# Single instead of double buffers for gathered tokens, their transposes and expert outputs, and 42 instead of 39 slots for expert weights

## Chip, cores and metric

The kernel runs on one core of a Trainium2 chip. The metric is the device time of one execution in microseconds (us); less is better. Three executions of the kernel before took 685.22, 686.05 and 686.43 us, the median being 686.05.

## What is computed

One layer of an encoder on 512 tokens of 1024 channels, in float32: RMSNorm, two attention branches, gates and an output projection; then a mixture of 32 experts, a final RMSNorm. The change touches only the experts. Cut to what matters:

```python
def hier_moe(h, w_rg, b_rg, w_re, b_re, w_g, w_u, w_d):
    """Top-1 group then top-2 experts within the group; experts are SwiGLU MLPs."""
    ...
    for gi in range(N_GROUPS):          # 4 groups of 8 experts, D = 1024, EXPERT_FF = 256
        hg = jax.nn.silu(jnp.einsum('nd,edf->nef', t, w_g[gi])) * jnp.einsum('nd,edf->nef', t, w_u[gi])
        hg = hg * combine[:, gi, :, None].astype(hg.dtype)
        out = out + jnp.einsum('nef,efd->nd', hg, w_d[gi])
    return out.reshape(b, s, d)
...
        x = x + hier_moe(h2, ...)
    return rmsnorm(x, final_norm_g)
```

All weights of all 32 experts are read, 3 MB an expert; a token uses two of them.

## The kernel before

**Stages.** Attention, gates and projections run first, with weights in 50 pieces (raw_pre, split into w_hi and w_lo). Behind the last piece the router computes logits for all tokens (its last product increments lgT_ps), DVE works out which token goes where, and PE, ACT, DVE, POOL and SP work through the experts. At the end POOL gathers the experts' outputs for each token (y_g), DVE adds them to x with their weights, and the final norm follows.

**Routing.** A long chain on DVE (L824 to L922) with small products on PE in between. It first writes gidx, the rows to gather (L870, map_ok 1), and ends with row_i, the places of the outputs, and ctl, the number of spare chunks (L922, route_ok). A map for spare chunks (more than 48 tokens for one expert) is multiplied on PE by spare_map() from oh_sl and ohc and copied by DVE at L938, which increments map_ok for the second time. The loop over spare chunks has no turn with these inputs. The one-hot tiles oh_sl and ohc lie in rt2 (24 to 32 KB of each partition).

**Pairs of experts.** 16 pairs p, each of expert p in the upper and expert 16 + p in the lower 64 rows. For each pair: POOL gathers up to 48 token rows for each expert from HBM into xg (L397, an indirect DMA that waits for its turn of the buffer: xt_ps, the transposes that read it); PE transposes xg into banks 4 and 5 (tokens_T, L1214) and ACT copies them to xT (L593); PE multiplies gate and up (gate_up, 32 matrix products of 128x512, and after each quarter moe_used rises by 2); ACT takes the sigmoid (L599), DVE the two products (L928, L930); PE transposes hid (hid_T, L1236), DVE copies hidT (L935); PE multiplies down (down, 16 products, moe_used by 2 after each half); ACT (L604) and DVE (L941) copy the result to y_sb, and ACT stores it to y_d (L608). The order on PE is written out: tokens_T(0), and then for each p: gate_up(p), for p = 0 spare_map(), tokens_T(p + 1), hid_T(p), down(p). On DVE, swiglu(0), the copy of hidT(0) and then L938 follow each other. xg, xT and y_sb have two buffers each, used in turn.

**Weights of the experts.** 192 transfers n of 512 KB each (L319, issued by SP), 12 to a pair, in the order of pair, k, expert: k = 0 to 3 are gate and up, k = 4 and 5 down. They land in a ring of RAW = 39 slots of 4 KB of each partition, raw[n % RAW]. The slots lie where earlier stages' tiles were, so in the first turn of the ring SP waits before some n until the memory is free. SP works through its queue in order, so a wait holds back all that is behind it. From n = RAW on each waits for the products that read the slot before (moe_used). The waits that matter here, in the kernel before:

```python
                if n == 32:
                    sp.wait_ge(h_ok, 2 * NT)
                    ...
                    sp.wait_ge(lgT_ps, 1)
                if n == 33:
                    sp.wait_ge(h2_st, 16 * NT)
                if n == 37:
                    sp.wait_ge(route_ok, 1)
                if n >= RAW:
                    sp.wait_ge(moe_used, (n - RAW) // 2 * 2 + 2)
```

h2_st says that the normed tokens are stored to HBM, from where xg is gathered.

Of the kernel before, what the change touches and what calls it, by code (L numbers as in the profile page):

```python
# [6 lines left out]
P = 128  # L7
D = 1024
# [33 lines left out]
def build(nc, x_in, pre_w, moe_w, gains, w_router, b_router, b_gate, t5_table, relpos, sinks, cst_in, onehot_in, out):  # L42
# [8 lines left out]
    with ExitStack() as ctx:  # L51
# [7 lines left out]
        def sem(name):  # L59
# [43 lines left out]
        h2 = at("h2", [P, NT, D], f32, Z + 0)  # L103
        rt = at("rt", [P, 2048], f32, Z + 16)
        rt2 = at("rt2", [P, 2048], f32, 24)
        xg = at("xg", [P, 2, D], f32, 16)
        y_sb = at("y_sb", [P, 2, D], f32, 24)
        xT = at("xT", [P, 2, KT, P], f32, 32)
        sg = at("sg", [P, FF], f32, 40)
        hid = at("hid", [P, FF], f32, 41)  # L110
        hidT = at("hidT", [P, 2, P], f32, 42)
        dump1 = at("dump1", [P, D], f32, Z + 20)
        y_g = at("y_g", [P, 2, NT, D], f32, Z + 36)

        raw_pre = [at(f"raw_pre{s}", [P, 1024], f32, raw0 + 4 * s) for s in range(SPLIT)]
        slot_kb = ([Z + 68 + 4 * n for n in range(9)] + [Z + 36 + 4 * n for n in range(8)]
                   + [Z + 24 + 4 * n for n in range(2)] + [raw0 + 4 * n for n in range(4)]
                   + [Z + 32] + [48 + 4 * n for n in range(8)] + [44]
                   + [Z + 4 * n for n in range(4)] + [Z + 16, Z + 20])
        RAW = len(slot_kb)  # L120
        TWOS = (RAW + 1) // 2
        raw = [at(f"raw{j}", [P, 1024], f32, kb) for j, kb in enumerate(slot_kb)]
# [116 lines left out]
        def _(sp):  # L239
# [56 lines left out]
            for n, (p, g, k) in enumerate(order):  # L296
                if n == 0:
                    sp.wait_ge(gate_add, 16)
                if n == 9:
                    sp.wait_ge(pe_steps, STEPS * P_OUT)  # L300
                if n == 17:
                    sp.wait_ge(merge_ok, 8)
                if 19 <= n < 23:
                    sp.wait_ge(lo_done, PRE - 3 + [(PRE - 4 + m) % SPLIT for m in range(4)].index(n - 19))
                if n == 23:
                    sp.wait_ge(wr_lo_ok, 1)
                if n == 24:
                    sp.wait_ge(pe_steps, STEPS * PRE)
                if n == 32:
                    sp.wait_ge(h_ok, 2 * NT)  # L310
                    sp.dma_start(gain[:, :], gains[2].partition_broadcast(P)).then_inc(gain_in, 16)
                    sp.wait_ge(lgT_ps, 1)
                if n == 33:
                    sp.wait_ge(h2_st, 16 * NT)
                if n == 37:
                    sp.wait_ge(route_ok, 1)
                if n >= RAW:
                    sp.wait_ge(moe_used, (n - RAW) // 2 * 2 + 2)
                sp.dma_start(raw[n % RAW][:, :], moe_w[NP * g + p, k]).then_inc(raw_in[n // 2 % TWOS], 16)  # L319
# [18 lines left out]
        def _(pool):  # L338
# [46 lines left out]
            rstd_of(1)  # L385

            pool.wait_ge(lgT_ps, 1)
            pool.memset(xg[:, :, :], 0.0).then_inc(xg_zero, 1)

            pool.wait_ge(map_ok, 1)  # L390
            pool.wait_ge(h2_st, 16 * NT)

            pool.wait_ge(xg_zero, 1)
            for p in range(NP):
                if p >= 2:
                    pool.wait_ge(xt_ps, p - 1)
                pool.indirect_dma_start(out=xg[:, p % 2, :], out_offset=None, in_=h2_d,  # L397
                                        in_offset=bass.IndirectOffsetOnAxis(ap=gidx[:, p:p + 1], axis=0),
                                        bounds_check=S - 1, oob_is_err=False).then_inc(xg_in[p % 2], 16)

# [17 lines left out]
            with pool.If(nov > 0):  # L418
                with pool.Fori(0, nov) as v:
                    pool.sem_inc(ov_go, 1)  # L420
                    pool.tensor_copy(gidx_ov, map_ov[:, bass.ds(v, 1)]).then_inc(ov_gi, 1)
                    wait_apart(pool, pool_seen, ov_gi, v + 1)
                    pool.indirect_dma_start(out=xg[0:SL, 0, :], out_offset=None, in_=h2_d,
                                            in_offset=bass.IndirectOffsetOnAxis(ap=gidx_ov, axis=0),
                                            bounds_check=S - 1, oob_is_err=False).then_inc(ov_x, 16)
# [12 lines left out]
        def _(act):  # L438
# [151 lines left out]
            def xt_evac(p):  # L590
                act.wait_ge(xt_ps, p + 1)
                for h in range(2):
                    ins = act.activation(xT[:, p % 2, 4 * h:4 * h + 4, :], bank[4 + h][:, :].rearrange("p (k q) -> p k q", k=4), ACT.Copy)  # L593
                ins.then_inc(xt_ok, 1)

            def sigmoid(p):
# [3 lines left out]

            def y_out(p):
                act.wait_ge(moe_used, PP * p + PP)
                stored(act, p % 2, p // 2)
                act.activation(y_sb[:, p % 2, 0:512], bank[6], ACT.Copy).then_inc(y_act, 1)  # L604
                act.wait_ge(y_act, p + 1)
                act.wait_ge(y_dve, p + 1)
                for g in range(2):
                    act.dma_start(y_d[(2 * p + g) * CH:(2 * p + g + 1) * CH], y_sb[64 * g:64 * g + CH, p % 2, :]).then_inc(y_st[p % 2], 16)  # L608

            xt_evac(0)  # L610
            for p in range(NP):
# [5 lines left out]
            act.wait_ge(route_ok, 1)  # L617
            nov = act.value_load(ctl[0:1, OVF:OVF + 1], min_val=0, max_val=OVF - 1)
            with act.If(nov > 0):
                stored(act, 0, NP // 2)  # L620
                with act.Fori(0, nov) as v:
                    act.wait_ge(ov_t, v + 1)
                    act.activation(xT[:, 0, :, 0:SL], bank[4][:, :].rearrange("p (k q) -> p k q", k=KT), ACT.Copy).then_inc(ov_xt, 1)
# [3 lines left out]
                    act.activation(y_sb[0:SL, 0, 0:512], bank[6][0:SL, :], ACT.Copy).then_inc(ov_ya, 1)  # L627
                    act.wait_ge(ov_ya, v + 1)
                    wait_apart(act, act_seen, ov_yd, v + 1)
                    act.dma_start(y_d[bass.ds((v + NE) * CH, CH)], y_sb[0:CH, 0, :]).then_inc(ov_st, 16)  # L630

            for i in range(NT):
                act.wait_ge(comb, NT + i + 1)
# [4 lines left out]
        def _(dve):  # L638
# [305 lines left out]
            with dve.If(nov > 0):  # L944
                stored(dve, 0, NP // 2)
                with dve.Fori(0, nov) as v:
                    dve.wait_ge(ov_sig, v + 1)
                    dve.tensor_tensor(hid[0:SL, :], bank[0][0:SL, 0:FF], sg[0:SL, :], ALU.mult).then_inc(ov_sil, 1)
                    dve.wait_ge(ov_sil, v + 1)
                    dve.tensor_tensor(hid[0:SL, :], bank[0][0:SL, FF:2 * FF], hid[0:SL, :], ALU.mult).then_inc(ov_hid, 1)  # L950
                    dve.wait_ge(ov_ht, v + 1)
                    dve.tensor_copy(hidT[:, :, 0:SL], bank[3][:, 0:2 * SL].rearrange("p (f q) -> p f q", f=2)).then_inc(ov_hT, 1)
                    dve.wait_ge(ov_y, v + 1)
                    dve.tensor_copy(y_sb[0:SL, 0, 512:1024], bank[7][0:SL, :]).then_inc(ov_yd, 1)


            dve.wait_ge(gain_in, 48)
# [21 lines left out]
        def _(pe):  # L979
# [230 lines left out]
            def tokens_T(p):  # L1210
                ge(pe, xt_ok, p)
                pe.wait_ge(xg_in[p % 2], 16 * (p // 2 + 1))
                for k in range(KT):
                    ins = pe.transpose(bank[4 + k // 4][:, k % 4 * P:(k % 4 + 1) * P], xg[:, p % 2, k * P:(k + 1) * P], ident)  # L1214
                ins.then_inc(xt_ps, 1)

            def gate_up(p):
# [4 lines left out]
                for q in range(4):  # L1222
                    landed(pe, raw_of(p, 0, q))
                    for kk in range(2):
                        kt = 2 * q + kk
                        for g in range(2):
                            r = slice(SL * g, SL * g + SL)
                            ins = mm(bank[p % 2][r, :], xT[:, p % 2, kt, r], raw[raw_of(p, g, q) % RAW][:, 512 * kk:512 * kk + 512],
                                     kt == 0, kt == KT - 1)
                    ins.then_inc(moe_used, 2)  # L1230

# [39 lines left out]
            with pe.If(nov > 0):  # L1271
                pe.wait_ge(y_act, NP)
                pe.wait_ge(y_dve, NP)
                with pe.Fori(0, nov) as v:
                    wait_apart(pe, pe_seen, ov_x, v * 16 + 16)
                    for k in range(KT):
                        ins = pe.transpose(bank[4][:, k * SL:(k + 1) * SL], xg[0:SL, 0, k * P:(k + 1) * P], ident[0:SL, 0:SL])
                    ins.then_inc(ov_t, 1)
                    pe.wait_ge(ov_xt, v + 1)
                    wait_apart(pe, pe_seen, ov_w, v * (16 * EP) + 16 * EP)  # L1280
                    for kt in range(KT):
                        ins = mm(bank[0][0:SL, :], xT[:, 0, kt, 0:SL], raw[kt // 2][:, 512 * (kt % 2):512 * (kt % 2) + 512], kt == 0, kt == KT - 1)
# [90 lines left out]
```

## Time and profile before

| | before |
|---|---|
| median of three runs | 686.05 us |
| the profiled execution, its own time | 685.07 us |
| its span, first to last instruction | 683.2 us |
| PE, PEld busy | 582.7, 362.4 us |
| DVE, ACT, POOL busy | 246.6, 212.3, 52.5 us |
| moved by DMA | 161.13 MB, 236 GB/s over the span |

Times within the execution are microseconds from the start of the span. PE is TensorE's products, PEld its weight loads, DVE VectorE, ACT ScalarE, POOL GpSimd, SP SyncE, and L319 is line 319 of the kernel before. A "DMA share" is the mean busy share of the 16 DMA engines. The trace gives h2_d and h_d one name, h_d. In the chain of work that ended last, "DMA raw<-moe_w" is the time from the issue of a transfer to its landing, with the transfers queued before it.

### The profile page before, as it was taken

The page shows a single profiled execution, that of the slowest core. Times are in us where ns is not written, and L with a number is a line of the kernel's source. Part 1 is how long each engine was busy: PE and PEld are TensorE (multiplying, and loading weights), DVE is VectorE, ACT ScalarE, POOL GpSimd, SP SyncE. Part 2 cuts the span into 40 slices and gives each one's busy share as a digit, 9 for nine tenths or more (in the row PEclk, how much of TensorE's full clock was granted, in tenths as well). Part 3 has the DMA queues.
Part 4 walks back from the last instruction along what each step waited for, and adds up shares of the span by engine and source line. Part 5 has one row for each costly group of instructions (what it writes and reads, how often), then busy time and mean ns, then how long its engine had stood idle before and what let it go on. Part 6 is the DMA issues. An engine that isn't in the chain of part 4 may idle for free.

```text
span 683.2 us, 8112 instructions
## 1 busy us (share of the span) xinstructions
PE 582.7 (85%) x2912; PEld 362.4 (53%) x2912; DVE 246.6 (36%) x580; ACT 212.3 (31%) x448; POOL 52.5 (8%) x69
## 2 busy tenths in 40 slices
PE   5999999888889989998989966998998987778730
PEld 3687888555555668877878854333333322222210
DVE  4213222566766644236544456111111111111145
ACT  6304332666555543552121441111111111111102
POOL 3300000000000000000000111001001000000035
PEclk9999999999999999999999985999999999999985
DMA  7696222100011123222479586999999999999956
GB/s 272 198 417 218 92 92 93 63 31 33 32 35 55 36 77 125 92 93 92 146 267 409 213 293 246 373 403 410 409 411 411 409 409 412 410 410 410 403 197 236
DMA packets 47333, 161.13 MB, mean 236 GB/s; under 512 B 6545, under 2 KB 7729, under 8 KB 47298
## 3 DMA queue, kind: packets, MB, share of 16 engines
q1 hardware_dynamic: 39506, 137.07, 52.5%
q0 software_dynamic: 5168, 15.21, 6.1%
q10 hardware_dynamic: 2624, 8.39, 3.1%
q8 instruction: 21, 0.34, 0.2%
q14 instruction: 14, 0.11, 0.0%
HBM read 149.61 MB, written 15.24 MB: 241 GB/s over the span
## 4 chain that ended last, share of the span: by engine, by line
PE 64%; DMA 17%; DVE 7%; ACT 6%; issue 4%; POOL 1%; SPq 0%; ACTq 0%; POOLq 0%; DVEq 0%
PE bank L981 48%; DMA raw<-moe_w 12%; PE wide L981 11%; DMA raw_pre<-pre_w 3%; PE wide L1086 2%; ACT w_hi L448 2%; PE bank L996 1%; ACT sc_a L516 1%; DMA y_g<-y_d,ismall 1%; DVE hidT L935 1%; PE bank L1236 1%; DVE hT_lo L656 1%; DVE hid L928 1%; DVE hid L930 1%; DVE w_lo L650 1%
## 5 line engine op out<-in xcount | busy, mean ns | idle before, releaser
L981 PE MATMUL bank<-raw,xT 128*64 128x512 f32 x512 | 119.3, 607 | 20.1 <-DMA raw<-moe_w 18.9
L650 DVE TENSOR_TENSOR w_lo<-raw_pre,w_hi 128x1024 fp32r<-128x1024 f32 x48 | 58.6, 1225 | 160.9 <-ACT w_hi L448 160.8
L981 PE MATMUL bank<-w_hi,hT_hi 128*128 128x512 f32 x224 | 94.3, 421 | 0.0
L448 ACT ACTIVATE w_hi<-raw_pre 128x1024 fp32r<-128x1024 f32 x50 | 52.7, 1058 | 127.4 <-PE bank L981 92.4
L981 PEld LDWEIGHTS bank<-raw,xT 128*64 128x64 f32 x512 | 35.7, 139 | 100.7 <-issue 64.4
L981 PE MATMUL bank<-w_hi,hT_lo 128*128 128x512 f32 x224 | 88.1, 393 | 0.0
L981 PE MATMUL bank<-w_lo,hT_hi 128*128 128x512 f32 x224 | 88.0, 393 | 0.0
L981 PE MATMUL wide<-raw,hidT 128*64 128x512 f32 x256 | 58.5, 599 | 8.3 <-DVE hidT L935 8.3
L928 DVE TENSOR_TENSOR hid<-bank,sg 128x256 f32<-128x256 f32 x16 | 6.8, 425 | 131.1 <-ACT sg L599 131.1
L981 PEld LDWEIGHTS bank<-w_hi,hT_hi 128*128 128x128 f32 x224 | 42.5, 190 | 18.5 <-issue 10.7
L981 PEld LDWEIGHTS bank<-w_hi,hT_lo 128*128 128x128 f32 x224 | 42.3, 189 | 9.1
L981 PE MATMUL bank<-hT_hi,w_hi 128*128 128x512 f32 x112 | 44.7, 399 | 1.6 <-ACT vaT L483 1.1
L981 PEld LDWEIGHTS bank<-w_lo,hT_hi 128*128 128x128 f32 x224 | 42.5, 190 | 6.3
L599 ACT ACTIVATE sg<-bank 128x256 f32<-128x256 f32 x16 | 6.1, 384 | 126.8 <-PE bank L981 126.8
L981 PE MATMUL bank<-hT_lo,w_hi 128*128 128x512 f32 x112 | 44.3, 395 | 0.0
L981 PE MATMUL bank<-hT_hi,w_lo 128*128 128x512 f32 x112 | 44.1, 394 | 0.0
L981 PEld LDWEIGHTS wide<-raw,hidT 128*64 128x64 f32 x256 | 17.0, 136 | 39.5 <-issue 26.8
L941 DVE COPY y_sb<-wide 128x512 f32<-128x512 f32 x16 | 11.1, 692 | 60.0 <-PE wide L981 60.0
L397 POOL DMA_INDIRECT xg<-h_d,ismall x16 | 16.0, 1000 | 182.4 <-PE bank L1214 157.0
L604 ACT ACTIVATE y_sb<-wide 128x512 f32<-128x512 f32 x16 | 9.6, 597 | 63.7 <-PE wide L981 63.7
L981 PEld LDWEIGHTS bank<-hT_hi,w_hi 128*128 128x128 f32 x112 | 21.4, 191 | 8.1 <-ACT vaT L483 1.6
L384 POOL DMA_DIRECT2D x<-x_in x2 | 1.5, 758 | 299.5 <-PE bank L996 299.5
(196 smaller groups left out, 774.9 us busy)
## 6 DMA issues: line engine op xcount, KB each, us to landing
raw<-moe_w SPq DMA_DIRECT2D x192, 512.0 KB, 15.4
raw_pre<-pre_w SPq DMA_DIRECT2D x50, 512.0 KB, 3.3
y_d<-y_sb ACTq DMA_DIRECT2D x32, 192.0 KB, 5.8
y_d<-zeros POOLq DMA_DIRECT2D x1, 4608.0 KB, 26.8
x<-x_in SPq DMA_DIRECT2D x4, 512.0 KB, 5.2
biasB<-diag_d SPq DMA_DIRECT2D x1, 2048.0 KB, 26.7
x<-x_in POOLq DMA_DIRECT2D x2, 1024.0 KB, 7.7
h_d<-h ACTq DMA_DIRECT2D x4, 512.0 KB, 6.3
```

The source lines that it names most:

```text
L397: pool.indirect_dma_start(out=xg[:, p % 2, :], out_offset=None, in_=h2_d, in_offset=bass.IndirectOffsetOnAxis(ap=gidx[:, p:p + 1], axis=0) ...
L448: act.activation(w_hi[s][:, :], raw_pre[s][:, :], ACT.Copy).then_inc(hi_done, 1)
L516: act.activation(sc[:, 0:nk], sc[:, 0:nk], ACT.Exp, scale=-1.0, bias=att[:, 0, u:u + 1], accum_out=att[:, 1, u:u + 1]).then_inc(p_ok, 1)
L604: act.activation(y_sb[:, p % 2, 0:512], bank[6], ACT.Copy).then_inc(y_act, 1)
L650: dve.tensor_tensor(w_lo[s][:, :], raw_pre[s][:, :], w_hi[s][:, :].bitcast(f32), ALU.subtract).then_inc(lo_done, 1)
L656: dve.tensor_tensor(hT_lo[:, dst[0], dst[1]], bank[4 + m % 2][:, :].rearrange("p (k q) -> p k q", k=4), hT_hi[:, dst[0], dst[1]].bitcast(f ...
L928: dve.tensor_tensor(hid[:, :], b[:, 0:FF], sg[:, :], ALU.mult).then_inc(sil_ok, 1)
L930: dve.tensor_tensor(hid[:, :], b[:, FF:2 * FF], hid[:, :], ALU.mult).then_inc(hid_ok, 1)
L935: dve.tensor_copy(hidT[:, :, :], bank[3][:, 0:FF].rearrange("p (f q) -> p f q", f=2)).then_inc(hidT_ok, 1)
L941: dve.tensor_copy(y_sb[:, p % 2, 512:1024], bank[7]).then_inc(y_dve, 1)
L981: return pe.matmul(dst, lhsT, rhs, start=first, stop=last)
L1086: ins = pe.transpose(bank[6][:, kt * P:(kt + 1) * P], sc[:, kt * P:(kt + 1) * P], ident)
```

## The change

The tiles xg, y_sb and xT lose their dimension of 2. They now lie at 16, 24 and 20 KB; y_g moves to 48 KB, over slots 24 to 31. The memory that comes free at 32 and 36 KB and at 28 KB becomes three slots: the first two at places 33 and 34 of the ring, the third at its end, 41. RAW is 42. The waits of SP for h2_st and route_ok move by two, and one is added: n = 41 waits for map_ok 2, since 28 KB is the half of rt2 in which ohc lies. With one buffer each, the gather of pair p waits for the transposes of p - 1 (before: of p - 2), and the copies to y_sb of p wait for the store of p - 1 (before: of p - 2). The same indices change in the loop for spare chunks.

```diff
-        xg = at("xg", [P, 2, D], f32, 16)
-        y_sb = at("y_sb", [P, 2, D], f32, 24)
-        xT = at("xT", [P, 2, KT, P], f32, 32)
+        xg = at("xg", [P, D], f32, 16)
+        y_sb = at("y_sb", [P, D], f32, 24)
+        xT = at("xT", [P, KT, P], f32, 20)
...
-        y_g = at("y_g", [P, 2, NT, D], f32, Z + 36)
+        y_g = at("y_g", [P, 2, NT, D], f32, 48)
...
-                   + [Z + 32] + [48 + 4 * n for n in range(8)] + [44]
-                   + [Z + 4 * n for n in range(4)] + [Z + 16, Z + 20])
+                   + [Z + 32] + [48 + 4 * n for n in range(8)] + [44, 32, 36]
+                   + [Z + 4 * n for n in range(4)] + [Z + 16, Z + 20] + [28])
...
-                if n == 33:
+                if n == 35:
                     sp.wait_ge(h2_st, 16 * NT)
-                if n == 37:
+                if n == 39:
                     sp.wait_ge(route_ok, 1)
+                if n == 41:
+                    sp.wait_ge(map_ok, 2)
...
-            pool.memset(xg[:, :, :], 0.0).then_inc(xg_zero, 1)
+            pool.memset(xg[:, :], 0.0).then_inc(xg_zero, 1)
...
-                if p >= 2:
-                    pool.wait_ge(xt_ps, p - 1)
-                pool.indirect_dma_start(out=xg[:, p % 2, :], out_offset=None, in_=h2_d,
+                if p >= 1:
+                    pool.wait_ge(xt_ps, p)
+                pool.indirect_dma_start(out=xg[:, :], out_offset=None, in_=h2_d,
...
-                    ins = act.activation(xT[:, p % 2, 4 * h:4 * h + 4, :], bank[4 + h][:, :].rearrange("p (k q) -> p k q", k=4), ACT.Copy)
+                    ins = act.activation(xT[:, 4 * h:4 * h + 4, :], bank[4 + h][:, :].rearrange("p (k q) -> p k q", k=4), ACT.Copy)
...
-                stored(act, p % 2, p // 2)
-                act.activation(y_sb[:, p % 2, 0:512], bank[6], ACT.Copy).then_inc(y_act, 1)
+                stored(act, (p + 1) % 2, (p + 1) // 2)
+                act.activation(y_sb[:, 0:512], bank[6], ACT.Copy).then_inc(y_act, 1)
...
-                stored(dve, p % 2, p // 2)
-                dve.tensor_copy(y_sb[:, p % 2, 512:1024], bank[7]).then_inc(y_dve, 1)
+                stored(dve, (p + 1) % 2, (p + 1) // 2)
+                dve.tensor_copy(y_sb[:, 512:1024], bank[7]).then_inc(y_dve, 1)
```

## Rows read from the trace of the kernel before

**Rows 1.** The page: busy us (share of the span) xinstructions of each engine.

```profile
PE 582.7 (85%) x2912; PEld 362.4 (53%) x2912; DVE 246.6 (36%) x580; ACT 212.3 (31%) x448; POOL 52.5 (8%) x69
```

**Rows 2.** Windows by stage: us, busy time and instructions by engine, PEclk, DMA share, GB/s.

```profile
404.00:418.00 14.00, 6.99 (x58) 6.51 (x58) 8.81 (x39) 3.37 (x6) 1.53 (x1) 0.57 1.02 416
418.60:426.00 7.40, 3.43 (x15) 2.12 (x16) 6.40 (x34) 1.08 (x2) 2.85 (x3) 0.50 0.26 68
426.00:446.00 20.00, 19.48 (x100) 7.53 (x98) 2.04 (x5) 2.06 (x4) 0.99 (x1) 0.90 0.96 356
...
446.00:646.00 200.00, 170.05 (x806) 59.76 (x804) 27.51 (x56) 28.93 (x56) 11.87 (x12) 1.00 1.03 411
```

**Rows 3.** The same view, half microseconds around the empty stretch.

```profile
418.50:419.00 0.50, 0.25 (x2) 0.04 (x1) 0.14 (x1) 0.00 (x0) 0.50 (x1) 0.50 0.31 123
...
419.50:420.00 0.50, 0.06 (x2) 0.00 (x0) 0.47 (x2) 0.00 (x0) 0.23 (x1) 0.50 0.00 0
420.00:420.50 0.50, 0.00 (x0) 0.00 (x0) 0.47 (x2) 0.00 (x0) 0.50 (x1) 0.50 0.71 107
...
426.00:426.50 0.50, 0.50 (x4) 0.07 (x2) 0.00 (x0) 0.00 (x0) 0.00 (x0) 0.50 0.71 123
426.50:427.00 0.50, 0.50 (x4) 0.24 (x2) 0.00 (x0) 0.00 (x0) 0.00 (x0) 0.50 0.66 180
```

**Rows 4.** Chain of work that ended last: start, us, what.

```profile
418.31 3.43 DMA xg<-h_d,ismall
...
453.67 6.89 PE bank L981 x32
...
466.55 6.89 PE bank L981 x32
...
558.56 17.21 DMA raw<-moe_w
...
632.68 16.41 DMA raw<-moe_w
...
649.13 1.96 PE bank L981 x8
```

**Rows 5.** Waits of SP in 403 to 445: waited for, us, times, longest.

```profile
SPq L319 <- DVE ismall L922: 13.9, 1, 13.9
```

**Rows 6.** Timeline of SP in three narrow windows: start, us, what, count.

```profile
410.16 1.76 SPq L319 DMA_DIRECT2D raw<-moe_w  x4
...
425.87 3.59 SPq L319 DMA_DIRECT2D raw<-moe_w  x4
...
431.10 4.25 SPq L319 DMA_DIRECT2D raw<-moe_w  x6
```

**Rows 7.** Timeline of all engines, 424 to 442: start, us, what, idle before.

```profile
435.31 1.09 PE L1214 MATMUL bank<-cst,xg 128*128 128x128 f32 x8
...
437.00 0.16 DVE L938 TENSOR_SCALAR ismall<-bank 64x24 int32<-64x24 f32 x1
```

**Rows 8.** Timeline of POOL, 418 to 442.

```profile
418.31 1.15 POOL L397 DMA_INDIRECT xg<-h_d,ismall  x1 [12.78 <-DVE ismall L870]
...
424.52 0.99 POOL L397 DMA_INDIRECT xg<-h_d,ismall  x1 [3.76 <-PE bank L1214]
437.17 0.99 POOL L397 DMA_INDIRECT xg<-h_d,ismall  x1 [11.66 <-PE bank L1214]
```

**Rows 9.** Tile xg: transposes (ns min/median/max, first and last start) and landings of gathers.

```profile
L1214 PE MATMUL bank<-cst,xg x128: 272/273/474, 421.8 to 635.6; 128*128 128x128 f32 x128
...
DMA to landing us min/median/max: 3.4/7.2/8.7
```

**Rows 10.** Tile y_sb: landings of its stores.

```profile
DMA to landing us min/median/max: 2.5/5.8/7.2
```

**Rows 11.** The page, DMA issues: count, KB each, median us to landing.

```profile
raw<-moe_w SPq DMA_DIRECT2D x192, 512.0 KB, 15.4
...
y_d<-y_sb ACTq DMA_DIRECT2D x32, 192.0 KB, 5.8
```

More of the change, by code:

```diff
@@ L422, in _ @@
                     wait_apart(pool, pool_seen, ov_gi, v + 1)
-                    pool.indirect_dma_start(out=xg[0:SL, 0, :], out_offset=None, in_=h2_d,
+                    pool.indirect_dma_start(out=xg[0:SL, :], out_offset=None, in_=h2_d,
                                             in_offset=bass.IndirectOffsetOnAxis(ap=gidx_ov, axis=0),
@@ L607, in y_out @@
                 for g in range(2):
-                    act.dma_start(y_d[(2 * p + g) * CH:(2 * p + g + 1) * CH], y_sb[64 * g:64 * g + CH, p % 2, :]).then_inc(y_st[p % 2], 16)
+                    act.dma_start(y_d[(2 * p + g) * CH:(2 * p + g + 1) * CH], y_sb[64 * g:64 * g + CH, :]).then_inc(y_st[p % 2], 16)
             xt_evac(0)
@@ L619, in _ @@
             with act.If(nov > 0):
-                stored(act, 0, NP // 2)
+                stored(act, 1, NP // 2)
                 with act.Fori(0, nov) as v:
                     act.wait_ge(ov_t, v + 1)
-                    act.activation(xT[:, 0, :, 0:SL], bank[4][:, :].rearrange("p (k q) -> p k q", k=KT), ACT.Copy).then_inc(ov_xt, 1)
+                    act.activation(xT[:, :, 0:SL], bank[4][:, :].rearrange("p (k q) -> p k q", k=KT), ACT.Copy).then_inc(ov_xt, 1)
                     act.wait_ge(ov_gu, v + 1)
@@ L626, in _ @@
                     act.wait_ge(ov_y, v + 1)
-                    act.activation(y_sb[0:SL, 0, 0:512], bank[6][0:SL, :], ACT.Copy).then_inc(ov_ya, 1)
+                    act.activation(y_sb[0:SL, 0:512], bank[6][0:SL, :], ACT.Copy).then_inc(ov_ya, 1)
                     act.wait_ge(ov_ya, v + 1)
                     wait_apart(act, act_seen, ov_yd, v + 1)
-                    act.dma_start(y_d[bass.ds((v + NE) * CH, CH)], y_sb[0:CH, 0, :]).then_inc(ov_st, 16)
+                    act.dma_start(y_d[bass.ds((v + NE) * CH, CH)], y_sb[0:CH, :]).then_inc(ov_st, 16)
             for i in range(NT):
@@ L939, in _ @@
                 dve.wait_ge(moe_used, PP * p + PP)
-                stored(dve, p % 2, p // 2)
-                dve.tensor_copy(y_sb[:, p % 2, 512:1024], bank[7]).then_inc(y_dve, 1)
+                stored(dve, (p + 1) % 2, (p + 1) // 2)
+                dve.tensor_copy(y_sb[:, 512:1024], bank[7]).then_inc(y_dve, 1)
             nov = dve.value_load(ctl[0:1, OVF:OVF + 1], min_val=0, max_val=OVF - 1)
             with dve.If(nov > 0):
-                stored(dve, 0, NP // 2)
+                stored(dve, 1, NP // 2)
                 with dve.Fori(0, nov) as v:
@@ L953, in _ @@
                     dve.wait_ge(ov_y, v + 1)
-                    dve.tensor_copy(y_sb[0:SL, 0, 512:1024], bank[7][0:SL, :]).then_inc(ov_yd, 1)
+                    dve.tensor_copy(y_sb[0:SL, 512:1024], bank[7][0:SL, :]).then_inc(ov_yd, 1)
             dve.wait_ge(gain_in, 48)
@@ L1213, in tokens_T @@
                 for k in range(KT):
-                    ins = pe.transpose(bank[4 + k // 4][:, k % 4 * P:(k % 4 + 1) * P], xg[:, p % 2, k * P:(k + 1) * P], ident)
+                    ins = pe.transpose(bank[4 + k // 4][:, k % 4 * P:(k % 4 + 1) * P], xg[:, k * P:(k + 1) * P], ident)
                 ins.then_inc(xt_ps, 1)
@@ L1227, in gate_up @@
                             r = slice(SL * g, SL * g + SL)
-                            ins = mm(bank[p % 2][r, :], xT[:, p % 2, kt, r], raw[raw_of(p, g, q) % RAW][:, 512 * kk:512 * kk + 512],
+                            ins = mm(bank[p % 2][r, :], xT[:, kt, r], raw[raw_of(p, g, q) % RAW][:, 512 * kk:512 * kk + 512],
                                      kt == 0, kt == KT - 1)
@@ L1276, in _ @@
                     for k in range(KT):
-                        ins = pe.transpose(bank[4][:, k * SL:(k + 1) * SL], xg[0:SL, 0, k * P:(k + 1) * P], ident[0:SL, 0:SL])
+                        ins = pe.transpose(bank[4][:, k * SL:(k + 1) * SL], xg[0:SL, k * P:(k + 1) * P], ident[0:SL, 0:SL])
                     ins.then_inc(ov_t, 1)
@@ L1281, in _ @@
                     for kt in range(KT):
-                        ins = mm(bank[0][0:SL, :], xT[:, 0, kt, 0:SL], raw[kt // 2][:, 512 * (kt % 2):512 * (kt % 2) + 512], kt == 0, kt == KT - 1)
+                        ins = mm(bank[0][0:SL, :], xT[:, kt, 0:SL], raw[kt // 2][:, 512 * (kt % 2):512 * (kt % 2) + 512], kt == 0, kt == KT - 1)
                     ins.then_inc(ov_gu, 1)
```

## The prediction

> **What bounds the kernel now.** I read the busy shares first [rows 1]: PE is busy for 582.7 of 683.2 us, which would make TensorE the bound, but that is a mean over unlike stages. The windows by stage [rows 2] say otherwise for the experts: from 446 to 646 us the DMA engines are at a share of 1.03 and move 411 GB/s without a break, while PE works 170 of 200 us. The chain of waits [rows 4] says which of the two ends last: from 558.56 us it runs through five waits of 15 to 17 us for raw<-moe_w (the first and the last of them are shown), the last ending at 649.09, and behind that comes a fixed tail (last products, store, gather, final norm) up to 683.2. So the end is set by the moment at which the stream of expert weights is through, and since the stream is full from 446 us on, by how many bytes are already through at 446. Only the DMA time left empty before that can be won or lost.
>
> The windows show where it is empty: 416 GB/s in 404 to 418, 68 GB/s in 418.6 to 426, 356 GB/s in 426 to 446 [rows 2]. The empty stretch is SP standing at a wait: 13.9 us for ismall of L922, which is route_ok [rows 5]. By 418.6 all 37 transfers that could be issued (n = 0 to 36) are through; at 425.87 SP goes on with n = 37 to 40 and from 431.10 with six more, as pair 0 frees its slots [rows 6].
>
> **What the change does, in order of n.** One transfer is 0.524 MB, 1.28 us at 411 GB/s [rows 2, 11].
>
> (a) Slots 33 and 34 (the second half of what was xT) need only lgT_ps, which SP has passed at n = 32. So two transfers more go out early, and h2_st, then n = 35 to 38, come behind them at 410.16 [rows 6]. The engines are full there, with the backlog lasting to 418.5 [rows 2, 3], so the two lengthen it to 418.6 + 2.55 = 421.15 us, into the empty stretch: a credit of 1.05 MB.
>
> (b) At route_ok (425.87) there are two slots to fill, n = 39 and 40, as there were two before (37, 38). They take 2.55 us and are through near 429: 1.05 MB.
>
> (c) n = 41 is the slot at 28 KB, under ohc, and it waits for map_ok 2. That is the second increment, made by DVE L938, behind swiglu(0) and the copy of hidT. Its instruction runs from 437.00 to 437.16 [rows 7]; nothing in the change brings it forward, since the copy of hidT ahead of it stands behind gate_up(0), the spare map, the transposes and hid_T(0) on PE. **SP issues in order**, so n = 42 and all after it stand behind this wait, though pair 0 frees slots before that: the four issues begun at 425.87 are over by 429.46, and 39 and 40 among them already take slots that pair 0 has read [rows 6]. Before, ten weights (n = 37 to 46) were issued between 425.87 and 435.35 [rows 6]; now two are. From near 429 until SP passes the wait nothing of the stream is queued. When it passes, 41 to 49 are free at once (42 + the 8 slots of gate_up(0)), some 11.5 us of transfers, and the stream is full again.
>
> (d) Gather of pair 0, on the way to the first product. It was issued at 418.31 as the engines ran empty, and its bytes moved from 420 on [rows 3, 8]; its landing took 3.43 us [rows 4], against a median of 7.2 for all sixteen [rows 9]. Now the weights of (a) still move until 421.15. Bounds: 0 (it overtakes them), and 3.8 us (7.2 - 3.4, a gather in the full stream). Only 1.15 us of them overlap with its bytes, and if the two share equally it loses half: I take 0.6 us, nearer to the first row since the load ends. The whole PE chain, L938 with it, moves by this.
>
> The Trainium skill (DMA: Bandwidth & Descriptors, Queues, rings and completion order) states that each DMA engine takes the queues in turn, packet by packet. By that rule the gather doesn't stand behind SP's backlog and the sum keeps the 0.6 us; one shared order would give the 1.15 us and a time 0.6 us later. The landing row agrees with the turns: gathers land in 7.2 us where weights take 15.4 [rows 9, 11].
>
> (e) xg once: gather p + 1 waits for the transposes of p, and not of p - 1. PE comes to the transposes of p + 1 only after hid_T, down and gate_up. A pair takes 12.88 us of PE (453.67 to 466.55 [rows 4]), 1.09 of it for the transposes [rows 7], so from issue to landing a gather may take some 11.7 us; the longest took 8.7 [rows 9]. Cost 0, with 3.0 us of cover; past that each pair pays the excess. Gather 1, one of the first two issued back to back before, now goes out where gather 2 did, at about 424.52 + 0.6 [rows 8], and falls into stretches empty in both kernels: 0. (f) xT once: it is written after transposes that stand behind gate_up(p) on PE: 0. (g) y_sb once: store p - 1 must have landed before the copies of p, and copies are 12.9 us or more apart; the longest landing is 7.2 us [rows 10], so even with 1.5 us for copy and issue 4 us of cover are left: 0. (h) y_g lies over slots 24 to 31, last used by n = 150 to 157 (pairs 12 and 13), and its first gather waits for the store of pair 14: 0. (i) The memset of xg halves, ahead of 12.78 us of idling on POOL [rows 8]: 0.
>
> **The sum**, over 426 to 446 us, at whose end both streams are full:
> before: 20 us x 356 GB/s = 7.12 MB.
> after: credit of (a) 1.05 + (b) 1.05 + what moves once the wait is passed. L938 ends at 437.16 + 0.6 (d) = 437.8; 0.1 to the issue; and the first microsecond after a standstill ran at 123 and 180 GB/s instead of 411, a loss of 0.6 us [rows 3]. That leaves 446 - 438.5 = 7.5 us x 411 = 3.08 MB. Together 5.18 MB.
> The stream is behind by 1.94 MB, or **4.7 us**, and the tail moves with it. The profiled execution took 685.07 us (683.2 span and 1.9 around it): 689.8. The median of the runs shown is 686.05, 1.0 above it, and I forecast against that: **690.8 us**. Bounds of (d): 4.1 and 7.9 us, so 690.2 and 694.0.
>
> **Rivals.**
> Faster: the third slot's wait is harmless and three transfers (3.84 us) go into the empty stretch, 682.2 us. This is the other side, and it has one condition: map_ok 2 must come before n = 40 is through, near 428.4; from there each microsecond later costs one. For it: the stretch 426 to 446 lost 20 x (411 - 356) / 411 = 2.7 us to slots that came late, which more slots would fill. Against: L938 stands at 437.00, 8.6 us too late [rows 7]. Chance 0.07.
>
> No change: the stream has slack somewhere behind 446 us, PE sets the end, and only (d) reaches it: 686.6 us. For: PE is busy for 85% of 446 to 646. Against: 411 GB/s throughout and the waits of the chain [rows 2, 4]. Chance 0.06.
>
> A loaded gather: (d) costs its full 3.8 us: 694.0 us. For: the median of landings; against: only 2.55 us of load are added. Chance 0.10.
>
> Single buffers show: a gather takes as long as a weight transfer (15.4 us [rows 11]) and with 1.1 us of transposes and 0.6 of start a pair takes 17.1 us on PE; 14 pairs on from 436.4, where transposes 1 end [rows 7], is 676 instead of 636 [rows 9]: 726 us. Against: 8.7 us at most in the same full stream [rows 9]. Chance 0.04.
> The Trainium skill (Trainium Kernel Development and Optimization, Best Practices) advises to double-buffer for performance, so that DMA and compute overlap. It speaks against this change and would give this rival's 726; the trace so far doesn't bear it out, since one buffer's cycle fits into a pair.
>
> **How the numbers follow.** Forecast 0.73. Range 688.0 to 694.5: below it, room for a restart quicker than my 0.6 us, for bytes that other queues move in the gap, and for the spread of runs (685.22 to 686.43); above it, the loaded gather. It leaves out the first, second and fourth rival, 0.17. A measurement here tells about 0.2% (1.4 us) from no change: faster 0.07, within 0.2% 0.06, slower 0.87.
>
> **What would show it.** Right: SP waits some 8 us for ismall of L938; the windows show almost no transfers between about 430 and 438; the stream is full from 440 to the end; the chain has the same tail, some 5 us later. PE's first wait for raw comes about a pair earlier (near 545 instead of 558), as a pair costs the stream 12 x 1.28 us of weights and 1 us of stores [rows 11] and up to 1 us of gather, some 17 us, and PE 12.9: its lead melts by 4 us a pair, and starts 4.1 us smaller. Steps (e) to (g) are wrong if PE waits for xg or xT after pair 1, or ACT for y_d. The prediction is wrong if the stretch 429 to 437 is filled, or if the windows behind 446 fall below a share of 1.03 in either kernel.

## The result and the profile after

The changed kernel takes 694.03 us (median of six runs, 692.29 to 697.05), the kernel before 686.24 us (median of six). The ratio is **1.0108**, with a 95% interval of 1.0088 to 1.0129: slower, inside the range of 688.0 to 694.5 by 0.5 us, and 3.2 us over the forecast of 690.8. The profiled executions took 692.29 and 685.07 us, 7.2 us apart; the first is the fastest of its six.

Windows by stage of the changed kernel, and in finer steps around the wait (us, busy time and instructions by engine, PEclk, DMA share, GB/s). They answer to [rows 2, 3]:

```profile
404.00:418.00 14.00, 7.23 (x58) 6.53 (x57) 9.10 (x40) 2.59 (x5) 0.50 (x1) 0.57 1.03 416
418.60:426.00 7.40, 2.44 (x12) 1.86 (x12) 5.86 (x32) 1.08 (x2) 0.78 (x2) 0.50 0.29 107
426.00:446.00 20.00, 19.48 (x98) 7.41 (x96) 2.05 (x5) 2.07 (x4) 1.25 (x2) 0.90 0.57 193
446.00:646.00 200.00, 165.94 (x786) 58.26 (x784) 26.79 (x55) 28.32 (x55) 12.86 (x13) 1.00 1.03 410
430.00:437.00 7.00, 6.95 (x50) 3.49 (x46) 0.86 (x3) 0.61 (x2) 0.00 (x0) 1.00 0.01 2
...
437.50:438.00 0.50, 0.50 (x4) 0.21 (x6) 0.00 (x0) 0.36 (x1) 0.49 (x1) 1.00 0.00 0
438.00:438.50 0.50, 0.50 (x6) 0.21 (x4) 0.00 (x0) 0.00 (x0) 0.49 (x1) 1.00 0.19 16
438.50:439.00 0.50, 0.50 (x6) 0.16 (x4) 0.00 (x0) 0.00 (x0) 0.00 (x0) 1.00 0.91 131
439.00:439.50 0.50, 0.50 (x4) 0.14 (x2) 0.00 (x0) 0.00 (x0) 0.00 (x0) 1.00 0.85 336
439.50:440.00 0.50, 0.50 (x4) 0.14 (x2) 0.00 (x0) 0.00 (x0) 0.00 (x0) 1.00 1.07 401
440.00:446.00 6.00, 6.00 (x30) 2.01 (x28) 0.69 (x1) 0.60 (x1) 0.00 (x0) 1.00 1.02 356
```

426 to 446 us move 193 GB/s instead of 356, and 430 to 437 us move 2. Behind 446 the stream is as full as before, 410 against 411 GB/s. The stretch that the two early slots were to fill is 107 instead of 68 GB/s.

Waits of SP in the changed kernel, 403 to 445 us (waited for, us in total, times, longest), which answer to [rows 5]:

```profile
SPq L321 <- DVE ismall L924: 13.0, 1, 13.0
SPq L321 <- DVE ismall L940: 11.7, 1, 11.7
```

The wait for route_ok has stayed (13.0 us), and there is a second one of 11.7 us, where some 8 were said, for L940, which is L938 of the kernel before. Timeline of the changed kernel (start, us, engine, line, what, idle before), which answers to [rows 7]:

```profile
422.53 1.97 PE L1216 MATMUL bank<-cst,xg 128*128 128x128 f32 x8 [3.79 <-DMA xg<-h_d,ismall]
...
425.67 9.15 PE L983 MATMUL bank<-raw,xT 128*64 128x512 f32 x32 [1.17 <-ACT xT L595]
...
437.33 0.16 DVE L940 TENSOR_SCALAR ismall<-bank 64x24 int32<-64x24 f32 x1
```

The map is copied at 437.33, 19.8 us behind the issue of gather 0 (417.50), against 18.7 us before (437.00 - 418.31). Chain of the work that ended last in the changed kernel (start, us, what), which answers to [rows 4]:

```profile
417.50 4.99 DMA xg<-h_d,ismall
...
527.74 19.67 DMA raw<-moe_w
...
547.45 1.96 PE bank L983 x8
...
639.54 15.82 DMA raw<-moe_w
...
659.69 3.68 PE wide L983 x16
```

The gather of pair 0 lands in 4.99 instead of 3.43 us. The last wait for raw ends at 655.36 (639.54 + 15.82) instead of 649.09. The first long wait in this chain, issued at 527.74, ends at 547.41: PE first waits for weights at 547 us, 14 us earlier than before (560.99 by its timeline). Behind the last wait the products of down(15) take 3.68 us again, and the rest up to the end of the span is 35.1 us against 34.1.

**How two profiles are compared here.** Ahead of the experts nothing was changed, and yet gather 0 is issued anywhere from 417.5 to 420.5 us in the executions below. So I read one length from each profile, called **the stretch**: from the issue of gather 0 to the end of the last wait for raw. It is 230.8 us before (649.09 - 418.31) and 237.9 after. What the engines moved can be counted from the same event. The first 28 us behind the issue of gather 0, before and after:

```profile
418.31:446.31 28.00, 23.52 (x114) 9.97 (x116) 8.46 (x40) 3.15 (x6) 4.12 (x4) 0.79 0.77 279
417.50:445.50 28.00, 21.95 (x108) 9.43 (x110) 8.45 (x40) 3.15 (x6) 3.13 (x3) 0.78 0.51 178
```

That is 7.81 and 4.98 MB. The 2.83 MB between them are 6.9 us at 411 GB/s, nearly the whole 7.1 us of the stretch.

### The profile page after: what moved, and what is told of

The parts are those of the page before. It is cut to its first block, busy times and chain, and to the rows that moved or that the text cites. A ratio compares the mean times of both kernels' runs of the same rounds, so it can differ in the third digit from the quotient of the medians.

```text
span 690.5 us, 8114 instructions
## 1 busy us (share of the span) xinstructions
PE 582.3 (84%) x2912; PEld 362.3 (52%) x2912; DVE 246.6 (36%) x580; ACT 212.3 (31%) x448; POOL 51.8 (8%) x69
## 4 chain that ended last, share of the span: by engine, by line
PE 63%; DMA 17%; DVE 7%; ACT 5%; issue 4%; SPq 1%; POOL 1%; ACTq 0%; POOLq 0%; DVEq 0%
PE bank L983 49%; DMA raw<-moe_w 15%; PE wide L983 9%; PE wide L1088 2%; ACT w_hi L450 2%; PE bank L998 1%; SPq L321 1%; DMA y_g<-y_d,ismall 1%; ACT sc_a L518 1%; DMA xg<-h_d,ismall 1%; DVE hT_lo L658 1%; DVE hidT L937 1%; PE bank L1238 1%; DVE sc_a L705 1%; ACT sc_b L518 1%
```

## Experiments

Each kernel was executed 5 to 12 times, and one of its executions was profiled. The ratios are to executions of the kernel before beside them, with medians of 686.6 to 687.0 us. "Last products" are the 16 products of down(15), "rest" is the span behind the stretch. The chains below show the rows from which the stretches come.

| kernel | stretch | last products | rest | median | ratio to before, 95% interval |
|---|---|---|---|---|---|
| before | 230.8 | 3.68 | 34.1 | 686.24 | |
| before again | 230.4 | 3.68 | 34.2 | 686.68 | 1.0002 (0.9991 to 1.0014) |
| after | 237.9 | 3.68 | 35.1 | 694.03 | 1.0108 (1.0088 to 1.0129) |
| after again | 237.1 | 3.68 | 34.1 | 696.24 | 1.0135 (1.0116 to 1.0155) |
| wait39: before and the wait | 238.3 | 3.68 | 35.2 | 695.52 | 1.0117 (1.0095 to 1.0139) |
| single39: single buffers alone | 231.2 | 5.38 | 36.5 | 689.16 | 1.0028 (1.0010 to 1.0045) |
| xg39: xg alone single | 231.3 | 3.68 | 34.6 | 688.06 | 1.0016 (1.0000 to 1.0031) |
| dummy39: single39 and two unread loads | 234.0 | 3.68 | 34.3 | 690.04 | 1.0052 (1.0033 to 1.0071) |
| slots41: no third slot, no wait | 231.0 | 5.38 | 36.9 | 687.79 | 1.0010 (0.9992 to 1.0028) |
| map42: after, map earlier | 230.5 | 3.68 | 34.8 | 688.59 | 1.0013 (0.9995 to 1.0032) |
| late42: slots41, third slot later | 229.8 | 3.68 | 34.4 | 687.02 | 1.0005 (0.9991 to 1.0020) |
| hold41: slots41, gather 0 alone | 228.4 | 5.38 | 35.7 | 686.41 | 1.0001 (0.9984 to 1.0017) |
| holdlate42: both | 228.7 | 5.38 | 37.3 | 686.59 | 1.0001 (0.9987 to 1.0015) |
| fill41: hold41, PE kept busy | 228.5 | 3.68 | 34.6 | 685.33 | 0.9975 (0.9957 to 0.9994) |

### Control: the kernels before and after once more

No edit.

> The kernel before, unchanged, as a control: what of the differences between two profiles is chance. If the parts ahead of the experts and behind the last weight vary from execution to execution by 2 to 3 us and the stretch between doesn't (my theory), the stretch from the issue of gather 0 to the last wait for raw is 230.8 us again, within 0.5, wherever it starts, and the ratio is 1 within 0.002. Rival: that stretch varies by microseconds too, and differences of 1 to 2 us between the other kernels in it say nothing.

> The changed kernel, unchanged, for a second profile. My theory: gather 0 lands in 4.8 to 5.2 us again, SP waits 11 to 12 us for the map, and the last wait for raw ends 237.9 us from the issue of gather 0, within 0.5; about 694 us. Rival: the size of the loss comes from chance in one profile, and the stretch differs by over a microsecond.

Chain of the kernel before, second profile:

```profile
420.42 3.48 DMA xg<-h_d,ismall
...
634.58 16.21 DMA raw<-moe_w
```

Chain of the changed kernel, second profile:

```profile
419.72 4.76 DMA xg<-h_d,ismall
...
640.95 15.82 DMA raw<-moe_w
```

The stretch is 230.4 and 237.1 us (each the last row's end minus the first row's start), though it starts 2.1 and 2.2 us later than in the first profiles. It repeats within 0.4 and 0.8 us (0.8 is more than the 0.5 that I had expected), and the change costs it 7.1 us in the one pair of profiles and 6.7 in the other. The medians lie further apart, by 7.8 and 9.5 us, and both profiled executions of the changed kernel were the fastest of their sets (692.76 us against a median of 696.24 in this one), so the profiles may show less than the usual loss; where the rest lies stays open. Below, single differences under a microsecond aren't read as effects.

### wait39: the wait alone

```diff
 # kernel before
                 if n == 37:
                     sp.wait_ge(route_ok, 1)
+                if n == 39:
+                    sp.wait_ge(map_ok, 2)
```

> The kernel before, with double buffers and 39 slots, and only SP's wait for map_ok 2 added at n = 39, the first transfer into a used slot. My theory: n = 37 and 38 move until about 428.5, then nothing until L938 has run at 437.2; 426 to 446 us move 4.1 MB instead of 7.1, 3.0 MB or 7.3 us less: 693.5 us (692 to 695). Rival (the wait costs little, the loss sits in the single buffers or in the place of y_g): under 688 us.

Chain of wait39, and its first 28 us behind the issue of gather 0:

```profile
420.39 3.52 DMA xg<-h_d,ismall
...
642.75 15.89 DMA raw<-moe_w
```

```profile
420.39:448.39 28.00, 23.42 (x112) 9.95 (x114) 8.46 (x40) 3.15 (x6) 4.14 (x4) 0.78 0.47 160
```

Double buffers, 39 slots, y_g in its old place, and one line more: 1.0117, a stretch of 238.3 us, 7.7 over the mean of the two profiles of before (230.6), and 160 GB/s in the 28 us behind the issue of gather 0, against 279 before. The 695.52 us measured are 2 us over the expected 693.5, and just past the 695 allowed for. In the stretch, the line alone costs as much as the whole change.

### single39 and xg39: the single buffers alone

single39 is the changed kernel with slot_kb, SP's waits and y_g as before. xg39 is the kernel before with only this:

```diff
-        xg = at("xg", [P, 2, D], f32, 16)
+        xg = at("xg", [P, D], f32, 16)
...
-                if p >= 2:
-                    pool.wait_ge(xt_ps, p - 1)
+                if p >= 1:
+                    pool.wait_ge(xt_ps, p)
```

> Single buffers for xg, xT and y_sb alone; ring of 39 slots, y_g and SP's waits as before. My theory (one buffer's cycle fits into a pair; the loss comes from SP's wait): no change, 685.5 to 687.0 us. Rival (the single buffers cost): 688 us or more, up to the full 694 of the changed kernel, and waits of PE for xg or of ACT and DVE for y_d behind pair 1.

> The kernel before with xg alone single. Theory A (single buffers cost only through gather 1, which moves from the empty stretch behind 420 to beside the weights behind 426, 0.26 MB or 0.6 us): as single xg, xT and y_sb together, about 231.2 us from gather 0 and 687.5 to 689 us. Rival (the cost seen with all three single comes from xT or y_sb): as before, 230.8 us and 686.8 us.

Chain of single39:

```profile
419.90 3.46 DMA xg<-h_d,ismall
...
635.33 15.80 DMA raw<-moe_w
...
655.48 5.38 PE wide L981 x16
```

Chain of xg39:

```profile
420.14 3.46 DMA xg<-h_d,ismall
...
635.59 15.81 DMA raw<-moe_w
```

Both stretches are 0.7 us over the mean of before, which alone is within what a stretch varied by, but both ratios are over 1 as well (single39's interval is clear of it, xg39's begins at 1.0000). So single buffers seem to cost a little, which I had put at nothing, and in the stretch xT and y_sb add nothing to xg. The size fits what gather 1 takes of the engines (0.26 MB, 0.6 us) when it moves from the empty stretch behind gather 0 to beside the weights behind 426; that this is the reason was foretold for xg39, but no run puts gather 1 elsewhere. The double-buffer rule of the Trainium skill (Trainium Kernel Development and Optimization, Best Practices) has the sign right here, as far as so small a difference tells; the 726 us that it would have given as a gather exposed in each pair are nowhere near. single39's median is 1.1 us over that of xg39, and its profile has last products of 5.38 us. That comes up again below.

### slots41 and dummy39: the two early slots

slots41, against the changed kernel:

```diff
-                if n == 41:
-                    sp.wait_ge(map_ok, 2)
...
-                   + [Z + 4 * n for n in range(4)] + [Z + 16, Z + 20] + [28])
+                   + [Z + 4 * n for n in range(4)] + [Z + 16, Z + 20])
...
-        y_g = at("y_g", [P, 2, NT, D], f32, 48)
+        y_g = [at("y_g0", [P, NT, D], f32, Z), at("y_g1", [P, NT, D], f32, 64)]
```

> The changed kernel without its third slot (28 KB) and without the wait for map_ok 2: single buffers, 41 slots, both tiles of y_g lying where no weight of the last pair goes. My theory: two transfers (2.55 us) move into the empty stretch and the stream never stands behind the map: 682.5 to 684.0 us. Rival (the stream isn't what sets the end, or single buffers cost): 686 us or more.

Chain of slots41:

```profile
420.29 4.82 DMA xg<-h_d,ismall
...
635.46 15.79 DMA raw<-moe_w
...
655.59 5.38 PE wide L981 x16
```

The loss is gone (231.0 us), so it hangs on the wait. But the expected gain isn't there, 687.79 instead of 682.5 to 684.0: **my expectation failed**. dummy39 asks why, with the two early transfers as mere load in single39:

```diff
                     sp.wait_ge(lgT_ps, 1)
+                    for m in range(2):
+                        sp.dma_start(idle_kb[m][:, :], moe_w[NP + 2 + m, 0]).then_inc(dummy_in, 16)
```

(idle_kb are tiles at 32 and 36 KB.)

> Single buffers and 39 slots, and two transfers of 512 KB more at n = 32, into the memory of slots 33 and 34, that nobody reads: the load of the two early slots without their gain. Theory A (the load delays gather 0 and with it the freeing of slots): gather 0 lands in about 4.9 us, and the end comes 1 to 1.5 us behind that of single buffers alone (232.3 instead of 231.2 us from gather 0; about 690.3 us). Theory B (the delay of gather 0 doesn't reach the stream): no change against single buffers alone, 689.2 us.

Chain of dummy39:

```profile
419.89 4.75 DMA xg<-h_d,ismall
...
637.78 16.06 DMA raw<-moe_w
```

The stretch is 2.7 us longer with the load alone (234.0 against 231.2; 1 to 1.5 were expected), and from there the two slots are worth 3.0 us (231.0 against 234.0), about what I had said, 2.55. Gather 0 lands 1.3 us later (4.75 against 3.46 us), and every later slot waits for PE to free it.

The rest of the 2.7 sits elsewhere. The last wait for raw is for two transfers, and in the traces their semaphore rises 32 times; the wait ends with the last rise. On the mean of the 32, dummy39 is only 0.9 us behind single39 (227.4 against 226.5 us from the issue of gather 0), but its last two come 2.5 us or more behind the thirtieth. In slots41 they come 1.4 us or more behind it, and in the other twelve profiles the gap between the thirtieth and the next is 0.7 us at most. Two of 32 are what one of the 16 DMA engines would give, so it looks as if one engine lagged; the trace doesn't name it. Why it does isn't shown: the changed kernel, map42 and late42 have the same early load and no such gap (0.14 us at most). So 0.9 us of the 2.7 are a shift of the whole, near what was expected, and the rest is a lag that the load need not bring.

### map42: the wait stays, the map comes earlier

In the changed kernel spare_map() moves behind the first quarter of gate_up(0), and on DVE the copy moves ahead of swiglu(0):

```diff
                     ins.then_inc(moe_used, 2)
+                    if p == 0 and q == 0:
+                        spare_map()
...
             for p in range(NP):
+                if p == 0:
+                    dve.wait_ge(map_ps, 2)
+                    dve.tensor_scalar(map_ov, bank[2][0:SL, 256:256 + OVF], float(FAR), None, ALU.add).then_inc(map_ok, 1)
                 swiglu(p)
```

> All 42 slots and the wait for map_ok 2, but the spare map is multiplied behind the first quarter of gate_up(0) and copied by DVE ahead of swiglu(0), so that the wait ends near 431 us instead of 437.5. My theory (each us of the wait's end behind 428.4 costs about one us, from a gain of 3.84 us): 684.5 us (683.5 to 686). Rival (the wait's place is of no matter): 694 us as the changed kernel.

Timeline of map42, and its chain:

```profile
431.03 0.17 DVE L937 TENSOR_SCALAR ismall<-bank 64x24 int32<-64x24 f32 x1 [5.43 <-PE bank L983]
```

```profile
418.07 4.96 DMA xg<-h_d,ismall
...
632.71 15.83 DMA raw<-moe_w
```

The copy starts 13.0 us behind gather 0's issue instead of 19.8, 6.9 us earlier, and the stretch is 230.5 instead of 237.9 us, 7.4 less. One microsecond of the wait is worth about one of the stretch, as expected. The level isn't: 688.59 for the expected 684.5. I had counted the full gain of three slots without what dummy39 shows, but that isn't all: the profiled execution took 685.10 us, 3.5 under the median, so its stretch, equal to that of before, doesn't tell why the median is 1.8 us over it.

### hold41, late42, holdlate42: what is left of the slots

hold41 is slots41, with SP held at n = 37 until gather 0 has landed, so that two transfers fill the stretch behind the gather and not beside it:

```diff
                 if n == 35:
                     sp.wait_ge(h2_st, 16 * NT)
+                if n == 37:
+                    sp.wait_ge(xg_in[0], 16)
```

late42 is slots41, with the slot at 28 KB entering the ring at n = 82, where no wait for the map is needed:

```diff
+        def slot_of(n):
+            return n % 41 if n < 82 else (n - 83) % 42
```

holdlate42 has both.

> The 41-slot kernel, with SP waiting at n = 37 until the gather of pair 0 has landed, so that nothing moves beside that gather, and n = 37 and 38 fill the stretch behind it. Theory A (two slots are worth 2.55 us, and the 41-slot kernel gave it back because the loaded gather landed in 4.8 instead of 3.4 us, PE freed its slots 1.4 us later, and gather 1 moved into the busy stretch, 0.6 us): gather 0 lands in 3.4 us again, the last wait for raw ends 1.5 to 2 us earlier counted from the issue of gather 0 than before (229 instead of 230.8 us), time 684 to 686 us. Theory B (early slots are worth nothing as PE frees later slots no sooner): as the 41-slot kernel, 231 us from gather 0 and about 687.5 us.

> The 41-slot kernel whose ring gains the third slot (28 KB) from transfer 82 on, without any wait for the map. Theory A (the stream is full behind 446 us, so a slot there is worth nothing): the same as with 41 slots, 231 us from the issue of gather 0 to the last wait for raw, about 687.5 us. Rival (more slots keep the DMA queue fuller in the long stretch): faster by up to 1.3 us, one transfer.

> The kernel with 41 slots and SP held at n = 37 until gather 0 has landed, whose ring gains the third slot at transfer 82. Theory A (a slot in the full stretch is worth nothing): as the held 41-slot kernel, 228.4 us from gather 0, 686.4 us. Rival (the late slot gave the 1.2 us seen between the 41-slot kernel and the one with the late slot): 227.2 us and about 685.2 us.

Chain of hold41, and its first 28 us behind the issue of gather 0:

```profile
419.97 3.33 DMA xg<-h_d,ismall
...
632.55 15.85 DMA raw<-moe_w
...
652.73 5.38 PE wide L983 x16
```

```profile
419.97:447.97 28.00, 23.61 (x114) 9.99 (x116) 8.46 (x40) 3.15 (x6) 3.14 (x3) 0.80 0.85 307
```

Chains of late42 and of holdlate42:

```profile
420.39 5.23 DMA xg<-h_d,ismall
...
634.35 15.83 DMA raw<-moe_w
```

```profile
420.47 3.56 DMA xg<-h_d,ismall
...
633.20 16.00 DMA raw<-moe_w
```

With gather 0 alone on the engines it lands in 3.33 us, and the stretch is 228.4 us, 2.2 under before, as foretold (1.5 to 2). The bytes agree: 307 GB/s instead of 279 over 28 us are 0.78 MB more, or 1.9 us. The slot of the full stretch is worth nothing: 228.7 with it against 228.4 without. late42 had been 1.2 us under slots41, but with the gather held the difference isn't there; on the mean of the 32 rises late42 isn't ahead of slots41 at all (225.4 against 224.9 us), so the 1.2 us come out of the lag of the last two in slots41. What holding the gather gains is thus nearer to the 1.4 us against late42 (whose gather takes 5.23 us instead of 3.33) than to the 2.5 against slots41.

The median of hold41, though, is near that of before (686.41 and 686.98 us, ratio 1.0001) and not within the expected 684 to 686. The end of its chain shows one reason: the 16 products of down(15) take 5.38 instead of 3.68 us. Windows of hold41:

```profile
646.00:652.00 6.00, 3.12 (x16) 0.76 (x12) 0.85 (x2) 0.38 (x1) 3.02 (x4) 1.00 0.90 339
652.70:653.70 1.00, 0.97 (x4) 0.37 (x6) 0.00 (x0) 0.00 (x0) 0.24 (x1) 0.79 0.91 352
653.70:656.50 2.80, 2.80 (x8) 0.73 (x6) 0.00 (x0) 0.00 (x0) 0.00 (x0) 0.50 0.96 370
656.50:658.10 1.60, 1.58 (x8) 0.37 (x4) 0.00 (x0) 0.00 (x0) 0.00 (x0) 0.94 0.22 87
```

The granted clock is at 0.79, 0.50 and 0.94 in turn through these products, so it falls to its lower level (1.2 of 2.4 GHz) and comes back. In the six microseconds ahead PE was busy for 3.12. The Trainium skill (TensorE: Matmul & The Clock Gate, Part 1) states that the clock is gated by how busy PE has been, and the trace agrees as far as the order of events goes.

Each execution's mean granted clock is on record too: 0.957 or 0.958 in the profiles that show this fall, 0.959 to 0.965 in the others. Of hold41's 12 executions 5 are at 0.958 or below, of the kernel before beside them 1 of 30. But the other 7 have a median of 686.02 us, only 0.9 below that of before, so the fall is a part of the answer at most, and the rest stays open.

### fill41: a version that is faster than both

hold41, with transposes of a constant in the waits of PE in pair 15: 3, 4 and 10 ahead of the last three quarters of gate_up(15), 9 ahead of hid_T(15), 4 ahead of down(15).

```diff
+            def keep_busy(n):
+                for _ in range(n):
+                    pe.transpose(bank[2][:, 0:P], ident, ident)
```

> The 41-slot kernel with SP held until gather 0 has landed, and 30 transposes of a constant more in pair 15, put into PE's waits for the last weights, for hid and for hidT, so that PE idles less ahead of the last products. My theory (held, the stretch to the last wait for raw is 2.2 us shorter than before, but in some executions, the profiled one among them, the granted clock falls behind that wait, the last 16 products take 5.4 instead of 3.7 us, and most of the gain is gone): the clock stays at 1.00 through the last products, the stretch is 228.4 us, and the time is 684.5 to 685.5 us, below the kernel before by 0.2 to 0.3%. Rival (the fall has nothing to do with PE's idling there, or the medians don't hold the gain for another reason): about 686.4 us as the held kernel, with last products of 5.4 us in the profile or a tail that is longer elsewhere.

Chain and windows of fill41:

```profile
420.14 3.56 DMA xg<-h_d,ismall
...
632.82 15.82 DMA raw<-moe_w
...
652.98 3.68 PE wide L983 x16
```

```profile
652.00:654.00 2.00, 1.90 (x12) 1.09 (x14) 0.43 (x1) 0.00 (x0) 0.99 (x1) 1.00 0.97 350
654.00:656.00 2.00, 2.00 (x12) 0.60 (x10) 0.00 (x0) 0.00 (x0) 0.00 (x0) 1.00 0.88 336
```

The stretch stays at 228.5, the clock at 1.00, the last products at 3.68 us, and the median is 685.33 us: **0.9975, interval 0.9957 to 0.9994**, faster than before, and within the 684.5 to 685.5 expected; the interval's upper end is close to 1. That the filling did it isn't settled by this: 9 of the 13 other profiles, with as much idling, kept the clock too, and the intervals of hold41 and fill41 overlap (0.9984 to 1.0017). Of fill41's 12 executions 1 is at a mean clock of 0.958 or below, where hold41 had 5, but of the kernel before beside fill41 it's 4 of 17. One of twelve comparisons this near to 1 should be repeated before it is built on.

## Why the prediction was right, and where it was off

**The bound and the wait: right.** The end is where the stream of weights is through, (c) SP stands at n = 41 for the map and the engines stand empty, and one line in the kernel before gives the same loss (wait39). Taking it away (slots41) or ending it 6.9 us sooner (map42) takes the loss out of the stretch, and leaves 0.1% of it in the ratio, with intervals that hold 1.

**The size: 4.7 us said, 7.1 and 6.7 measured** in the two pairs of profiles, and 7.8 and 9.5 in the medians. The second set of executions of the changed kernel, at 696.24 us, lies above the range, whose upper end was set by another mechanism, a fully loaded gather. So the direction, the bound and the wait were reasoned out, but that the first median fell inside by 0.5 us is partly luck. The terms of the sum, profile against profile:
- (d), gather 0. It landed 1.56 us later (1.28 in the second pair of profiles), not 0.6. That is also more than the 1.15 us put down for one shared order, so it doesn't decide between the two ways of sharing. PE made good 0.4 of that (gate_up(0) took 9.15 instead of 9.56 us, as it started 0.7 us later and the clock is at 1.00 from 430 us on in both), and the map came 1.1 us later counted from the gather: 0.5 us more than said.
- The restart. I took 0.1 + 0.6 us. From the end of L940 (437.49) to 440.0 the engines moved 0.44 MB (half-microseconds at 0, 16, 131, 336 and about 400 GB/s), where the full rate makes 1.03: a loss of 1.4 us, 0.7 more than said. The Trainium skill (DMA: Bandwidth & Descriptors, Latency and other measured facts) has the first byte of such a transfer some 0.6 us behind the issue. The trace agrees (nothing until 438.0), but the full rate came only 2 us behind the issue.
- The rate behind it. I priced the rest up to 446 at 411 GB/s, but 440 to 446 moves 356 in the changed kernel, and as little in the kernel before (350); 6 us x 55 GB/s are 0.33 MB, 0.8 us.

4.7 + 0.5 + 0.7 + 0.8 = 6.7 us, against 6.9 by the bytes of the first 28 us. The kernel before had the same slow six microseconds inside its 7.12 MB, and I had set a measured sum on one side against a rate of another stretch on the other.

**(e) single xg, said 0: perhaps 0.7 us by itself** (single39, xg39). In the changed kernel gather 1 falls into the gap that the wait makes, so there it may well be free, as the sum had it. The cover of the buffers was right: behind 440 us PE never waits for xg and ACT never for y_d. (f), (g), (h), (i) show no cost: xg39 and single39 have the same stretch, and with y_g in four different places the rest behind it is 34.1 to 34.8 us wherever the last products take 3.68, but for 35.1 and 35.2 in one profile of the changed kernel and in wait39, which has y_g in the old place.

**The rivals.** "Faster" had its condition right, and its value wrong: even with no wait, three slots minus one bring at most 0.8 us of the stretch (late42; nothing in slots41) and nothing in the medians, in part because of what they put beside gather 0. "A loaded gather" was less than half of the truth: 1.56 us of the 3.8. "Single buffers show" lives on as some 0.7 us of the stretch. "No change" is refuted by wait39. PE's first wait for raw ended at 547, where 545 was said; the 558 that I set beside it was the issue of a transfer, and PE's first wait before ended at 561, so it came 14 us earlier instead of 13.

## What to carry to other kernels

A slot in memory that comes free late isn't worth its place early in a ring that one queue fills in order: the wait for it holds back every transfer behind it, and in a stage bound by transfers, as this one, a microsecond in which the DMA engines stand empty was about a microsecond of the end. Load that is pulled forward has to be weighed against what it lands beside: two transfers, worth about 3 us, made the one gather that everything else waits for land 1.3 us or more later, and holding them back by one wait brought a part of the gain out in the profiles, if not clearly in the medians. Price both sides of a sum from the same stretch of the trace, count it from an event behind the work that varies, and look at how long a restart takes (here it lost 1.4 us).

## What I had not expected of the hardware

- In 4 of the 14 profiles the granted TensorE clock falls to its lower level behind the last wait for weights, and the last 16 products take 5.38 instead of 3.68 us. PE's busy time in the ten microseconds ahead of that wait's end is the same, 7.4 to 7.5 us, in those that fall and in those that don't (fill41 aside, which fills them). So the fall is partly chance, and it can eat 1.7 us that an edit has won elsewhere.
- Two transfers more ahead of the gather made it land in 4.75 to 5.23 us in every profile that had them (five kernels, six profiles), against 3.33 to 3.56 without. There is nothing between.
- Unchanged work ahead of the experts ends up to 3 us apart from execution to execution (gather 0 issued at 417.50 to 420.47), which is more than most effects here. A length inside the profile that begins behind that work repeated within 0.4 and 0.8 us.
- The last wait for two weights ends with the last of 32 rises of a semaphore, and these are spread over 9 to 12.6 us, though one transfer takes 1.28 us of the full stream. The last two can come 1.4 to 2.5 us behind the rest (slots41, dummy39), and two kernels that moved the same bytes in their first 28 us (slots41 and late42, 291 and 292 GB/s) then differ by 1.2 us in the stretch.
